# Key phase: scaled tokens, the shift as a row added to the keys, its dot products on VectorE

**Profiler page.** The page is one execution under the profiler, slowest core; times in us unless marked ns, Lnnn a source line. Parts: engine busy times, 40 slices in busy tenths (PEclk is TensorE's granted clock), DMA queues, the critical chain, the costliest instruction groups (busy, mean ns, idle before and its releaser), DMA issues.

```text
span 464.0 us, 8700 instructions; the slowest of 8 cores (454.8 to 464.0 us)
## 1 busy us (share of the span) xinstructions
PE 441.6 (95%) x3286; PEld 395.5 (85%) x3286; DVE 311.2 (67%) x763; ACT 160.0 (34%) x404; POOL 43.3 (9%) x153
## 2 busy tenths in 40 slices
PE   7889999999999999799999999999999999999991
PEld 6657776996997887698888889989799999999991
DVE  2324345598877873787888478986787777777614
ACT  1524465731586541424343341101432222230003
POOL 0000010000010010000011010000322222230000
PEclk9879999999999999899999999999999999999997
DMA  7998999763798259487479859998378998888911
GB/s 174 287 314 251 282 343 328 253 248 136 238 298 305 97 204 289 191 273 287 181 233 348 279 168 335 304 311 295 114 274 260 342 307 287 277 280 287 292 61 47
DMA packets 25189, 116.91 MB, mean 252 GB/s; under 512 B 3174, under 2 KB 6808, under 8 KB 15548
## 3 DMA queue, kind: packets, MB, share of 16 engines
q1 hardware_dynamic: 19620, 97.88, 64.9%
q0 software_dynamic: 4656, 16.87, 10.5%
q10 hardware_dynamic: 872, 1.62, 1.0%
HBM read 114.16 MB, written 2.20 MB: 251 GB/s over the span
## 4 chain that ended last, share of the span: by engine, by line
PE 81%; DMA 7%; DVE 6%; DVEq 3%; ACT 1%; issue 1%; SPq 1%; ACTq 0%
PE ps L485 50%; DMA ada_panel<-in_w_ada 5%; PE ps L535 3%; DMA w_ring<-in_w_v 3%; PE ps L536 3%; PE ps L540 2%; DVEq L1167 2%; PE ps L649 2%; PE ps L650 2%; PE ps L651 2%; PE ps L566 2%; PE ps L499 1%; PE ps L672 1%; PE ps L701 1%; DVE ada_prod L1218 1%
## 5 line engine op out<-in xcount | busy, mean ns | idle before, releaser
L485 PE MATMUL ps<-x_then_h,w_ring 128*128 128x136 f32 (+2 forms) x736 | 99.7, 292 | 0.0
L485 PEld LDWEIGHTS ps<-x_then_h,w_ring 128*128 128x128 f32 x736 | 92.0, 189 | 7.1 <-issue 4.0
L485 PE MATMUL ps<-h,w_ring 128*128 128x136 f32 x672 | 78.1, 279 | 0.3 <-ACT u_rows L1137 0.3
L485 PEld LDWEIGHTS ps<-h,w_ring 128*128 128x128 f32 x672 | 77.9, 190 | 0.5 <-ACT u_rows L1137 0.5
L1218 DVE CUSTOM_DVE_ANT_0 ada_prod<-ada_ring,silu_bc 128x1024 f32<-128x1024 f32 x48 | 58.6, 1221 | 6.0 <-DMA ada_ring<-in_w_adaT 4.2
L485 PE MATMUL ps<-ffn_act,w_ring 128*128 128x134 f32 x352 | 40.5, 277 | 0.0
L485 PEld LDWEIGHTS ps<-ffn_act,w_ring 128*128 128x128 f32 x352 | 40.4, 189 | 0.0
L414 POOL DMA_DIRECT2D ada_ring<-in_w_adaT x24 | 12.9, 538 | 260.8 <-DVEq L1222 199.1
L1137 ACT ACTIVATE u_rows<-ps,ffn_consts 128x136 f32<-128x136 f32 x44 | 16.3, 374 | 59.1 <-PE ps L485 57.2
L1112 ACT ACTIVATE squares<-residual 128x136 f32<-128x136 f32 (+1 forms) x16 | 5.0, 316 | 64.4 <-DVEq L1554 64.4
L535 PE MATMUL ps<-w_key_hi,h_hi 128*128 128x512 f32 x56 | 25.0, 446 | 0.0
(11 more groups left out here) (348 smaller groups left out, 766.2 us busy)
## 6 DMA issues: line engine op xcount, KB each, us to landing
w_ring<-in_w_own SPq DMA_DIRECT2D x68, 1024.0 KB, 6.0
ada_ring<-in_w_adaT POOLq DMA_DIRECT2D x24, 512.0 KB, 7.4
ada_panel<-in_w_ada SPq DMA_DIRECT2D x7, 1024.0 KB, 7.4
x_then_h<-in_x SPq DMA_DIRECT2D x8, 528.0 KB, 9.9
w_ring<-in_w_v SPq DMA_DIRECT2D x8, 512.0 KB, 8.2
w_ring<-in_x_tok SPq DMA_DIRECT2D x8, 448.0 KB, 6.1
w_key<-in_w_k SPq DMA_DIRECT2D x3, 512.0 KB, 8.9
ada_gate_k<-in_w_adaT POOLq DMA_DIRECT2D x3, 512.0 KB, 10.5
```

Source lines behind the costliest of these rows:

```text
L485: last = mm(out, ring[:, s % NS, col:col + P], x, start=(k == 0), stop=(k == kts - 1))
```

**Starting point.**

| | before |
|---|---|
| median of the runs | 465.04 us |
| the profiled execution's time | 465.93 us |
| its span, slowest core | 464.0 us |
| spans of the eight cores | 454.8 to 464.0 us |
| granted TensorE clock of the slowest core | 0.979 |

**Reference program.**

```python
mod = jax.nn.silu(c) @ prm['w_ada'] + prm['b_ada']
sh1, sc1, g1, sh2, sc2, g2 = jnp.split(mod[:, None, :], 6, axis=-1)
h = x * (1 + sc1) + sh1
z = h @ prm['w_in']
qa, ka, va, qm, km, vm, ig, fg, og, ga, gb = jnp.split(z, Z_OFFSETS, axis=-1)
...
x = layer_norm(ALPHA * x + g1 * (merged @ prm['w_out']), prm['ln1_w'], prm['ln1_b'])
...
```

**Patch.** The panels of the first product hold only the scale half of w_ada. Tokens are scaled, not shifted, before the key products. The shift halves are loaded behind x in the same queue, each into the second half of a panel buffer, and VectorE takes their dot products with the broadcast SiLU(c) (`shift_dot`). That broadcast is no longer loaded but made at the start: VectorE puts SiLU(c) on diagonals, TensorE multiplies them with ones (`silu_rows`), ScalarE copies. The product of the shift with the key weights is one row vector (`ck`), broadcast to all partitions by TensorE and added to the seven key tiles by VectorE. The gates get the product of the shift with their weights as a column for the first two thirds of the tokens; the last 320 prompt tokens and the sample's tokens are shifted in place by ScalarE (`shift_in`). GpSimd's first load of a later panel also waits for the last shift dot product.

```diff
         PIECES = ((0, MO, 0), (MO, NO, 1))
...
@@ -353,21 +355,17 @@
         @block.sync
         def _(sp):
             sp.dma_start(c2[:, :, :], io["c_cols"]).then_inc(S["c2_in"], 16)
-            for s in range(2):
-                sp.dma_start(pan[:, 0, s * D:s * D + D], io["w_ada1"][0][:, s * D:s * D + D]).then_inc(pan0_in[s], 16)
+            sp.dma_start(ident[:, :], io["ident"]).then_inc(S["id_in"], 16)
             for k in range(KT):
                 wait(sp, S["pan_used"], k - 1)
-                if k == 1:
-                    sp.wait_ge(pan0_in[1], 16)
-                if k:
-                    sp.dma_start(pan[:, k % 2, :], io["w_ada1"][k]).then_inc(pan_in[k % 2], 16)
+                sp.dma_start(pan[:, k % 2, 0:D], io["w_ada1"][k]).then_inc(pan_in[k % 2], 16)
                 if k < 2:
                     sp.dma_start(wk[:, k, :], io["w_k"][:, k, :]).then_inc(wk_in[k], 16)
                 elif k % 2 == 0:
                     sp.dma_start(wk[:, k:k + 2, :], io["w_k"][:, k:k + 2, :]).then_inc(wk_in[k], 16)
                 sp.dma_start(xh[:, k, :], io["x"][:, k, :]).then_inc(x_in[k], 16)
-            for s in range(2):
-                sp.dma_start(sbc[:, s, :], io["c_bc"][:, s, :]).then_inc(c_in[s], 16)
+                wait(sp, S["shd_used"], k - 1)
+                sp.dma_start(pan[:, k % 2, D:2 * D], io["w_adaT"][k]).then_inc(sh_in[k % 2], 16)
             sp.dma_start(wg[:, :, :], io["w_g"]).then_inc(S["wg_in"], 16)
...
             pool.wait_ge(S["pan_used"], KT)
+            pool.wait_ge(S["shd_used"], KT)
...
             def ada_panel(k):
 
-                if k:
-                    pe.wait_ge(pan_in[k % 2], 16 * ((k + 1) // 2))
+                pe.wait_ge(pan_in[k % 2], 16 * (k // 2 + 1))
                 for c in range(KT):
-                    if k == 0 and c % 4 == 0:
-                        pe.wait_ge(pan0_in[c // 4], 16)
                     r = slice(32 * (c % 4), 32 * (c % 4) + 32)
-                    last = mm(ps[r, 0, 0:2 * P], scp[:, c, :], pan[:, k % 2, 2 * P * c:2 * P * (c + 1)], start=(c < 4), stop=(c >= 4),
+                    last = mm(ps[r, 0, 0:P], scp[:, c, :], pan[:, k % 2, P * c:P * (c + 1)], start=(c < 4), stop=(c >= 4),
                               skip_group_check=True)
                 last.then_inc(S["pan_used"], 1)
 
             def ada_turn(k):
 
                 pe.wait_ge(S["asm_rdy"], k + 1)
+                mm(ps[:, 0, P:P + 2], asm[:, k % 2, 0:P], sel2[:, :], start=True, stop=True, skip_group_check=True).then_inc(S["at_rdy"], 1)
+
+            def silu_rows(s):
+
+                pe.wait_ge(S["dg_rdy"], s + 1)
                 for i in range(2):
-                    last = mm(ps[:, 0, 2 * P + 2 * i:2 * P + 2 * i + 2], asm[:, k % 2, i * P:(i + 1) * P], sel2[:, :], start=True, stop=True,
-                              skip_group_check=True)
-                last.then_inc(S["at_rdy"], 1)
+                    mm(ps[:, 4 + 2 * s + i, :], one1[:, :], dg[:, s, i * 512:i * 512 + 512], start=True, stop=True).then_inc(S["sb_rdy"], 1)
...
-            constant(20)
+                    mm(ps[:, 1, 0:P], one1[:, :], one1[:, :], start=True, stop=True)
+
+            constant(14)
+            silu_rows(0)
             pe.wait_ge(S["scp_rdy"], 1)
             ada_panel(0)
-            constant(3)
+            silu_rows(1)
             pe.wait_ge(S["sel_in"], 16)
             ada_turn(0)
             constant(5)
...
+                        pe.wait_ge(S["sb_cp"], 4)
...
                 wait(pe, S["kt_free"], n)
+                if n == 2:
+                    pe.wait_ge(S["shm_rdy"], KT)
+                    for k in range(KT):
+                        r = slice(32 * (k % 4), 32 * (k % 4) + 32)
+                        last = mm(ps[r, 0, NW:NW + 1], wg[:, k, :], mod[:, 0, k, 0:1], start=(k < 4), stop=(k >= 4), skip_group_check=True)
+                    last.then_inc(S["gshift_rdy"], 1)
+                    pe.wait_ge(S["hb_rdy"], KT)
                 for k in range(KT):
                     r = slice(32 * (k % 4), 32 * (k % 4) + 32)
                     last = mm(ps[r, n, 0:NW], wg[:, k, :], xh[:, k, n * NW:(n + 1) * NW], start=(k < 4), stop=(k >= 4), skip_group_check=True)
                 last.then_inc(S["gate_part"], 1)
 
+            pe.wait_ge(S["shb_rdy"], 1)
+            pe.wait_ge(S["kt_free"], 3)
+            for k in range(KT):
+                r = slice(32 * (k % 4), 32 * (k % 4) + 32)
+                last = mm(ps[r, 3, :], scp[:, k, :], wk[:, k, :], start=(k < 4), stop=(k >= 4), skip_group_check=True)
+            last.then_inc(S["ck_part"], 1)
+
             for h in range(HB):
                 if h == 0:
                     pe.wait_ge(S["kt_free"], JT)
+                if h == 2:
+                    pe.wait_ge(S["ck_cp"], 1)
+                    mm(ps[:, 3, :], asm[:, 0, 0:P], ktok[:, JT, :], start=True, stop=True).then_inc(S["ck_rdy"], 1)
                 if h == 1:
...
+            pe.wait_ge(S["kc_rdy"], 1)
...
+            for i in range(4):
+                a.wait_ge(S["sb_rdy"], i + 1)
+                A(sbc[:, i // 2, i % 2 * 512:i % 2 * 512 + 512], ps[:, 4 + i, :], ACT.Copy).then_inc(S["sb_cp"], 1)
+
+            def shift_in(i):
+
+                a.wait_ge(S["shm_rdy"], i + 1)
+                a.wait_ge(S["hl_rdy"], i + 1)
+                a.wait_ge(S["hs_rdy"], i + 1)
+                A(xh[:, i, X_KV:TP], xh[:, i, X_KV:TP], ACT.Identity, bias=mod[:, 0, i, 0:1])
+                A(xh[:, i, TP:NX], xh[:, i, TP:NX], ACT.Identity, bias=mod[:, 0, i, 1:2]).then_inc(S["hb_rdy"], 1)
...
+                    A(h_hi[:, 0, 0:J0 * P], xh[:, 0, 0:J0 * P], ACT.Identity, scale=mod[:, 1, 0, 0:1]).then_inc(S["hh_rdy"], 1)
...
-                A(xh[:, k, 0:TP], xh[:, k, 0:TP], ACT.Identity, scale=mod[:, 1, k, 0:1], bias=mod[:, 0, k, 0:1]).then_inc(S["h_rdy"], 1)
-            for s in range(2):
-                a.wait_ge(c_in[s], 16)
-                A(sg_tmp[:, s, :], sbc[:, s, :], ACT.Sigmoid).then_inc(S["sl_e"], 1)
-            a.wait_ge(S["sls_rdy"], 1)
-
+                A(xh[:, k, 0:TP], xh[:, k, 0:TP], ACT.Identity, scale=mod[:, 1, k, 0:1]).then_inc(S["h_rdy"], 1)
+                if k >= 2:
+                    shift_in(k - 2)
...
-            for j in range(JT):
+            shift_in(KT - 2)
+            for j in range(3):
                 k_take(j)
+            shift_in(KT - 1)
+            for j in range(3, JT):
+                k_take(j)
+            a.wait_ge(S["gshift_rdy"], 1)
+            A(sg2[:, 0, 0:1], ps[:, 0, NW:NW + 1], ACT.Copy)
+            a.drain()
             for n in range(3):
                 a.wait_ge(S["gate_part"], n + 1)
-                A(gp[:, n * NW:(n + 1) * NW], ps[:, n, 0:NW], ACT.Copy).then_inc(S["gate_cp"], 1)
+                if n < 2:
+                    A(gp[:, n * NW:(n + 1) * NW], ps[:, n, 0:NW], ACT.Identity, bias=sg2[:, 0, 0:1]).then_inc(S["gate_cp"], 1)
+                else:
+                    A(gp[:, n * NW:(n + 1) * NW], ps[:, n, 0:NW], ACT.Copy).then_inc(S["gate_cp"], 1)
+            a.wait_ge(S["ck_part"], 1)
+            A(ktok[:, JT, :], ps[:, 3, :], ACT.Copy).then_inc(S["ck_cp"], 1)
...
+            dve.wait_ge(S["id_in"], 16)
+            for s in range(2):
+                V.tensor_tensor(dg[:, s, :].rearrange("p (c d) -> p c d", c=KT), ident[:, :].unsqueeze(1).to_broadcast([P, KT, P]),
+                                scp[:, :, s:s + 1].to_broadcast([P, KT, P]), ALU.mult).then_inc(S["dg_rdy"], 1)
...
+            def shift_dot(i, s):
+
+                if s == 0:
+                    dve.wait_ge(sh_in[i % 2], 16 * (i // 2 + 1))
+                if i == 0:
+                    dve.wait_ge(S["sb_cp"], 4)
+                V.tensor_tensor_reduce(ada_prod[:, :], pan[:, i % 2, D:2 * D], sbc[:, s, :], 1.0, 0.0, ALU.mult, ALU.add, ast[:, i % 2, s:s + 1])
+                if s == 0:
+                    drain()
+                else:
+                    dve.drain().then_inc(S["shd_used"], 1)
+                    V.tensor_scalar(mod[:, 0, i, :], ast[:, i % 2, :], small[:, C_BADA + i:C_BADA + i + 1], None, ALU.add).then_inc(S["shm_rdy"], 1)
+
             def ada_mod(k):
 
                 dve.wait_ge(S["pan_used"], k + 1)
-                V.tensor_copy(asm[:, k % 2, :], ps[:, 0, 0:2 * P]).then_inc(S["asm_rdy"], 1)
+                V.tensor_copy(asm[:, k % 2, 0:P], ps[:, 0, 0:P]).then_inc(S["asm_rdy"], 1)
+                if k >= 2:
+                    shift_dot(k - 2, 1)
                 dve.wait_ge(S["at_rdy"], k + 1)
-                V.tensor_scalar(mod[:, 0, k, :], ps[:, 0, 2 * P:2 * P + 2], small[:, C_BADA + k:C_BADA + k + 1], None, ALU.add)
-                V.tensor_scalar(mod[:, 1, k, :], ps[:, 0, 2 * P + 2:2 * P + 4], bada1[:, k:k + 1], None, ALU.add)
+                V.tensor_scalar(mod[:, 1, k, :], ps[:, 0, P:P + 2], bada1[:, k:k + 1], None, ALU.add)
...
-            for s in range(2):
-                dve.wait_ge(S["sl_e"], s + 1)
```

(62 more changed lines are left out.)

**Predicted.** It took a ring of landing, product, copy and dot to bound the key phase, and a later row chain the stage behind. Terms -2 + 5.5 us gave 465 to 468 us; it predicted 468 us, range 459 to 477.

**After the run.** Slower: a run takes 2.6% more time than it did.

| | before | after |
|---|---|---|
| median of the runs | 464.60 us | 476.31 us |
| ratio to before, 95% interval | | 1.0257 (1.0216 to 1.0298) |
| span of the slowest core in the profiled execution | 464.0 us | 474.5 us |
| gate products begin, median of the eight cores | 68.26 us | 70.45 us |
| from there to the transposes behind the row chain, median | 37.11 us | 45.69 us |

What follows compares the result with a forecast made beforehand.

Steps and rivals of the forecast that it cites:

- TensorE saves some 0.6 us a step: Key phase: half the panel product's columns and one of two turns go, some 0.6 us of a 6.52 us step.
- The third panel product: Early key phase: scale halves land earlier, so this product comes near 20 us instead of 25.3.
- The ring of transfer, product and dot: Key phase: landing, product, copy and dot in a ring, 7 to 8 us a step, phase ending near 69 us.
- TensorE's own extra work: Behind the key phase: gate column, product with the shift and its broadcast add about 3 us on TensorE.
- The tail: Behind the key phase: row chain some 7 us later, costing 5.5 us, which contains TensorE's own 3 us.
- slack at the transposes: TensorE's transposes behind the row chain: about 1.3 us of the row chain's 7 us lateness is absorbed there.
- The additions: VectorE, behind the key phase: three dots at the end and seven additions of 128x512, together some 4.5 us.
- -2 + 5.5: Whole kernel: 2 us gained by the key phase's end, 5.5 us lost behind it, giving 465 to 468 us.
- the way to slower: Ring costs 8.5 us a step, key phase ends near 73 us, row chain 9 us late: 475 us.
- slower by over 2%: Whole kernel: the outcome of a time more than 2% above the kernel before, given chance 0.22.

**Why the prediction was right about the losses and short in their sizes.**

The main cause of the slower kernel is the order in one transfer queue. The load of each shift half waits for a dot product, and the next scale half stands behind it, so that transfer, panel product, copy and dot form a ring. With the shift load put one place further back and nothing else changed, the kernel took 465.15 us instead of 476.31, against 464.38 us for the kernel before in the same comparison. The second cause is what keeps that kernel from being faster than before: a row chain on VectorE that starts too late. The key phase was then shorter than before (gates at 59.87 us, 68.26 before), and the stage behind it, from the gate products to the transposes that need the row chain, longer by 10 us (47.08 against 37.11). With the shift load put back and the three modulation tiles (dot products of later panels) taken behind the gram product as well, it took 462.18 us. Set beside the kernel before, the ring is not the larger part of the 11.7 us: the gates began only 2.2 us later in the median, and the stage behind them took 8.6 us more. It is the main cause because it ate the 8.4 us that the key phase gains without it.

- **TensorE saves some 0.6 us a step.** Held: 5.83 us against 6.52 us where nothing else bound. The third panel product was put near 20 us instead of 25.3; it came at 21.7 on the slowest core, 21.1 in the median.
- **The ring of transfer, product and dot makes a step 7 to 8 us, the key phase ends near 69 us, a gain of 2 us.** The mechanism was right, the term was mis-sized: 8.18 us a step on the slowest core (7.75 in the median), gates at 72.28 us, where they had begun at 71.12. Instead of -2 it is +1.2 us on the slowest cores and +2.2 us in the median. In one round of the ring 3.01 us went by from a panel product's start to the issue of the next scale half, and 5.67 us from there to its product, 8.68 us one after the other.
- **TensorE's own extra work, about 3 us.** Held: 2.70 us, on every core of the kernel with the three modulation tiles moved behind the gram product.
- **The tail costs 5.5 us, row chain 7 us later, 1.3 us of it slack at the transposes.** This is the step that failed most. The row chain, VectorE's work on the gate rows, came 10.9 us later relative to the gates (25.71 against 14.82 us), and the stage grew by 8.6 us in the median, 10.1 us on the slowest cores. Two things were missing. The first tile came 10.9 us after its load was issued (73.86 to 84.72), much as before (62.17 to 72.94), but before this ran beside the key phase, and now VectorE stands still for it; the transfers are fully busy there (DMA share 1.00 from 72 to 98 us). Relative to the gates the first tile so began 10.6 us later, and 4.26 us of additions came behind the tiles; some 4 us of the two went into pauses that VectorE had made there before. And the slack was counted at the wrong place: TensorE does not first wait at the transposes but in the value products, because ScalarE's queue has the row chain's logarithm ahead of the copies that free the banks. That stop is 4.13 us, and the granted clock behind it was 0.67 for 9.2 us; with the stop gone the value products ran at 1.00. Stop and low clock are some 7.1 of the 7.4 us by which the stage on the slowest core (47.19 us) exceeds the 39.81 us without them. A lateness of the forecast size would have cost less than forecast: with only the additions moved behind the row chain, the chain began 21.7 us behind the gates in the median, 6.9 us later than before, and the stage was 40.20 us, 3.1 us above before and mostly TensorE's own work. The 3.8 us of lateness beyond that cost another 5.5 us.
- **The additions, some 4.5 us on VectorE.** 4.26 us by the trace. Moved behind the row chain alone, they bring 3.9 us (472.46 us), so they were paid.
- **Sum.** -2 + 5.5 was forecast, +1.2 + 10.1 is what the slowest cores show. 476.31 us lies at the high end of the range, close to the 475 us that the prediction gave for the way to slower: a longer ring and a row chain 9 us late. That way had been named, but slower by over 2% was given a chance of 0.22; the sum that was put forward, 468 us, missed by 8 us. That the result lies in the range is owed to the range's width, not to the sum.

The Trainium skill's page "TensorE: Matmul & The Clock Gate" says in the table under its title that ScalarE, VectorE and GpSimd have strictly first-in, first-out queues. The trace agrees: copies of finished products start at 102.33, right behind the logarithm that had waited 5.34 us. The Trainium skill's page "DMA: Bandwidth & Descriptors", section Rules for kernel authors, advises to issue a transfer early and to wait for its semaphore late; with the shift load put further back, the scale halves are issued earlier in this way, and the kernel took 11.2 us less.

Left open: how much of the 10.9 us from the first tile's issue to its use is the full queue; no run varied what is loaded beside it.

**What to carry to other kernels.**

A load that waits for a consumer holds back all that is issued behind it in its queue; put such a load behind the loads that have no such wait, and look for the closed ring of issue, landing, use and release before trusting a saving in one engine. When work moves to an engine with idle time, ask what stands behind it in that engine's order: here 4.26 us of additions and a wait for late loads sat ahead of a chain that another engine's queue needed. Slack is to be read at the first engine that waits, which may wait through a third one. And a delay taken away at one wait can come back at the next: with the additions moved, TensorE reached the loop behind the gram product sooner and stopped there for some 2 us, until VectorE, now without a pause, had its operand.

**What the runs showed of the hardware that was not expected.**

The stop of 4.13 us in the value products was followed by a granted clock of 0.67 over the next 9.2 us, although TensorE was busy through all of them; the same happened with the shift load further back (stop 4.87 us, its last 1.28 us in the second of these lines, the table by stretches of that kernel's slowest core):

```profile
74.00:80.00 6.00, 6.00 (x46) 6.00 (x45) 5.51 (x11) 4.18 (x16) 0.98 (x2) 1.00 0.98 316
...
90.00:97.00 7.00, 5.72 (x23) 5.72 (x24) 6.70 (x5) 1.94 (x10) 0.00 (x0) 0.55 0.39 130
97.00:108.00 11.00, 11.00 (x68) 9.03 (x66) 9.18 (x22) 3.89 (x12) 0.54 (x1) 1.00 0.58 191
```

Of the two levels, 1.2 and 2.4 GHz, a mean of 0.55 is mostly the lower. With the additions moved, the stop was 0.30 us and the 80 products took 13.80 us instead of 16.77. On the slowest core of the changed kernel the lower clock so cost some 3.0 us (16.77 - 13.80) on top of the stop.

The length of a stop did not decide this alone. With the three tiles moved behind the gram product, TensorE stops for 2.0 us on every core at the end of the loop there. In the tables by stretches from the end of that stop, the first line is of core 0, the second of core 5 of the same execution; TensorE was busy in both, at a granted clock of 1.00 and of 0.57:

```profile
199.00:211.00 12.00, 11.98 (x94) 10.91 (x95) 10.67 (x30) 2.04 (x9) 1.06 (x2) 1.00 0.86 279
...
199.70:211.70 12.00, 12.00 (x57) 10.87 (x58) 7.25 (x21) 0.28 (x1) 0.53 (x1) 0.57 0.61 188
```
